# Left-side transposes moved in between matmuls at the ends of three mixers, and a sum of branches taken by quarters

**Profiler page.** How to read it: one execution, slowest core, us unless ns; L and a number is a source line. 1 busy time by engine, 2 the same in 40 slices (tenths; PEclk the granted TensorE clock), 3 DMA queues, 4 the chain that set the end, 5 groups by cost and what they waited for, 6 DMA issues and landing times.

```text
span 1760.3 us, 24860 instructions
## 1 busy us (share of the span) xinstructions
PE 1725.3 (98%) x9532; PEld 1491.2 (85%) x9532; DVE 1211.2 (69%) x1394; ACT 878.0 (50%) x1084; POOL 104.3 (6%) x153
## 2 busy tenths in 40 slices
PE   8999999999999999999899999999999999999998
PEld 7888899878888888888788888988887788778887
DVE  6766799565776686767567766886557665567666
ACT  5444575754444454446664444755337634454443
POOL 0000021120000000002600000000000100000000
PEclk9999999989999999999999999999999999999999
DMA  8555465324655555553336555454554454446552
GB/s 269 191 189 191 133 207 168 107 86 144 205 189 185 184 191 191 191 179 117 108 96 215 191 191 184 155 188 142 186 192 144 144 191 143 168 131 227 183 194 89
DMA packets 214385, 298.27 MB, mean 169 GB/s; under 512 B 12517, under 2 KB 170282, under 8 KB 214314
## 3 DMA queue, kind: packets, MB, share of 16 engines
q1 hardware_dynamic: 214250, 297.27, 51.7%
q10 hardware_dynamic: 64, 0.02, 0.0%
HBM read 296.21 MB, written 1.05 MB: 169 GB/s over the span
## 4 chain that ended last, share of the span: by engine, by line
PE 46%; DVE 3%; ACT 1%; POOL 0%; issue 0%; DMA 0%; DVEq 0%; POOLq 0%; SPq 0%; ACTq 0%
PE PS L439 13%; PE PS L340 7%; PE PS L341 7%; PE PS L445 6%; PE PS L395 4%; PE PS L359 3%; DVE wlo L323 1%; PE PS L334 1%; PE PS L336 1%; PE PS L335 1%; DVE conv_acc L1119 1%; PE PS L1993 0%; PE PS L879 0%; PE PS L728 0%; DMA raw<-in_w_in 0%
## 5 line engine op out<-in xcount | busy, mean ns | idle before, releaser
L318 ACT ACTIVATE whi<-raw 128x2048 fp32r<-128x2048 f32 (+2 forms) x286 | 535.0, 1872 | 424.3 <-PE PS L445 313.3
L323 DVE TENSOR_TENSOR wlo<-raw,whi 128x2048 fp32r<-128x2048 f32 (+2 forms) x286 | 639.5, 2239 | 143.1 <-ACT whi L318 142.7
L439 PE MATMUL PS<-XT,whi 128*128 128x512 f32 x2016 | 506.5, 394 | 3.6 <-ACT whi L781 2.3
L439 PEld LDWEIGHTS PS<-XT,whi 128*128 128x128 f32 x2016 | 368.2, 190 | 73.2 <-issue 4.4
L445 PEld LDWEIGHTS PS<-XT,wlo 128*128 128x128 f32 x2016 | 274.0, 190 | 18.9
L445 PE MATMUL PS<-XT,wlo 128*128 128x256 f32 x2016 | 280.7, 282 | 0.0
L341 PE MATMUL PS<-whi,aT 128*128 128x512 f32 x400 | 156.3, 391 | 0.0
L340 PE MATMUL PS<-whi,aT 128*128 128x512 f32 x400 | 156.2, 390 | 0.0
L340 PE MATMUL PS<-whi,XT 128*128 128x512 f32 (+2 forms) x320 | 125.3, 393 | 0.1
L341 PE MATMUL PS<-whi,XT 128*128 128x512 f32 (+2 forms) x320 | 122.1, 383 | 0.0
L623 ACT ACTIVATE aT<-ff_a 128x512 fp32r<-128x512 f32 x50 | 31.6, 631 | 171.1 <-PE PS L395 162.0
(11 more groups left out here) (428 smaller groups left out, 2262.9 us busy)
## 6 DMA issues: line engine op xcount, KB each, us to landing
raw<-in_w_in SPq DMA_DIRECT2D x112, 512.0 KB, 4.5
raw<-in_ffn_w_up SPq DMA_DIRECT2D x88, 512.0 KB, 4.4
raw<-in_ffn_w_down SPq DMA_DIRECT2D x88, 512.0 KB, 4.1
raw<-in_ffn_w_gate SPq DMA_DIRECT2D x87, 512.0 KB, 4.5
raw<-in_ssm_w_in SPq DMA_DIRECT2D x48, 512.0 KB, 4.5
raw<-in_w_ffn_in SPq DMA_DIRECT2D x44, 512.0 KB, 4.2
raw<-in_w_ffn_out SPq DMA_DIRECT2D x22, 512.0 KB, 4.2
raw<-in_ssm_w_out SPq DMA_DIRECT2D x16, 512.0 KB, 4.2
```

Of the source, the lines that this page charges most:

```text
L318: act.activation(whi[s][:, 0:size], raw[s][:, 0:size], ACT.Copy).then_inc(hi_done, 1)
L323: dve.tensor_tensor(wlo[s][:, 0:size], raw[s][:, 0:size], whi[s][:, 0:size].bitcast(FP32), ALU.subtract).then_inc(lo_done, 1)
L439: return pe.matmul(o, whi[n % SLOTS][:, sl], XT[:, k, :, :].rearrange("p a n -> p (a n)"), start=(k == 0), stop=False)
```

**Timings so far.**

- time, median of 3 runs: 1765.61 us (1765.01 to 1765.67)
- the profiled execution's own time: 1762.0 us
- its span in the profile: 1760.3 us
- mean granted clock of TensorE: 0.995
- TensorE matmul busy: 1725.3 us (98%), 9532 instructions
- VectorE busy: 1211.2 us (69%)
- ScalarE busy: 878.0 us (50%)
- GpSimd busy: 104.3 us (6%)
- DMA engines, share of the span on weights: 51.7%

**Task.**

```python
h = rmsnorm(x, g[0])
(mq, mk, mv, mo, mi, mf, dq, dk, dv, rq, rk, rv, rg, gates) = split_in(h @ w_in[l])
hm = sigmoid(mo) * head_rms(mlstm(...))          # 4 heads of 256
hd = rmsnorm(diff_attention(...), diff_subln[l]) * (1.0 - lam_init)   # 8 heads of 128
hr = silu(rg) * head_rms(retention(...))         # 4 heads of 256
gm, gd, gr = jnp.split(jax.nn.sigmoid(gates), 3, axis=-1)
y = gm * (hm @ w_mlstm_out[l]) + gd * (hd @ w_diff_out[l]) + gr * (hr @ w_ret_out[l])
y = y @ w_out[l]
x = x + rmsnorm(y, g[1])
h2 = rmsnorm(x, g[2])
a, u = jnp.split(h2 @ w_ffn_in[l], 2, axis=-1)
f = (jax.nn.silu(a) * u) @ w_ffn_out[l]
x = x + rmsnorm(f, g[3])
```

**Patch.**

- mLSTM and retention: the 16 transposes stand ahead of the fourth of the four gate blocks (`gate_chunks`) instead of behind it.
- Differential attention: eight transposes (heads 0 to 3) stand ahead of the last fill step, four (heads 4 and 5) behind the last head's values, and four (heads 6 and 7) behind the first block of the output product.
- The first block of every output product takes its high-half matmuls in two parts of two PSUM banks each; only the second part waits (`hold`) for the earlier contents of its banks to be read.
- `Y` is summed in four quarters of 256 columns; the gating product of the first two is taken by quarter. Eight of its transposes stand ahead of the first block of the `w_out` product and eight behind it. Splits and copies on ScalarE and VectorE are reordered to match.
- In `post_dve` the products by the gain and the variances stand in another order, and the variance's scaling is one instruction for both column halves.

The number of matmuls and transposes does not change.

```diff
+        def mul_out_held(pe, n, lefts, cells, hold):
+            s = n % SLOTS
+            wait_high(pe, n)
+            for part in (cells[0:2], cells[2:4]):
+                if part == cells[2:4]:
+                    pe.wait_ge(*hold)
+                for k in range(2):
+                    for t, c in part:
+                        sl = slice(k * DM + c * 512, k * DM + (c + 1) * 512)
+                        by_high(pe, psD[:, 2 * t + c, :], lefts[k][0](t), lefts[k][1](t), whi[s][:, sl], k == 0)
+            wait_block(pe, n)
+            for k in range(2):
+                for t, c in cells:
+                    sl = slice(k * DM + c * 512, k * DM + (c + 1) * 512)
+                    m = pe.matmul(psD[:, 2 * t + c, :], lefts[k][0](t), wlo[s][:, sl], start=False, stop=False)
+            m.then_inc(block_used, 1)
...
-        def left_pe(pe, S, src, ready):
-            for b in range(4):
+        def left_pe(pe, S, src, ready, blocks_of=range(4)):
+            for b in blocks_of:
                 pe.wait_ge(*ready(b))
...
-        def left_act(act, S, Xh, base=0):
-            for b in range(4):
+        def left_act(act, S, Xh, base=0, blocks_of=range(4)):
+            for b in blocks_of:
                 act.wait_ge(S["lt"], base + b + 1)
...
-        def left_dve(dve, S, Xh, Xl, base=0):
-            for b in range(4):
+        def left_dve(dve, S, Xh, Xl, base=0, blocks_of=range(4)):
+            for b in blocks_of:
                 dve.wait_ge(S["lh"], base + b + 1)
...
-        def project_pe(pe, S, n, Xh, Xl, base=0, by_tile=None, by_half=None):
+        def project_pe(pe, S, n, Xh, Xl, base, cells, hold, turn_rest=None, by_tile=None, by_half=None):
...
                         for k in (2 * b, 2 * b + 1)]
-                if by_tile and b == 3:
+                if b == 0:
+                    mul_out_held(pe, n, left, cells, hold)
+                    if turn_rest is not None:
+                        turn_rest()
+                elif by_tile and b == 3:
                     last_product(pe, n + b, left, by_tile)
                 else:
-                    mul_out(pe, n + b, 0, left, b == 0, b == 3, by_half=by_half if b == 3 else None)
+                    mul_out(pe, n + b, 0, left, False, b == 3, by_half=by_half if b == 3 else None)
...
         B = sems("b2", "in x0 e gr gcolt gcol acc tap silu cp gev vone hs yv fcp s seg w W o sq var r h "
-                       "lt lh ll dm nm de aw at atc ssq lam dtab rtab zsq zvar zr half")
+                       "lt lh ll dm nm de aw at atc ssq lam dtab rtab zsq zvar zr half y1")
...
+        def gate_chunks(pe, n, gev, turns):
+            for k in range(4):
+                if k % 2 == 0:
+                    pe.wait_ge(B["gev"], gev + k // 2)
+                if k == 3:
+                    turns()
+                mul_rows(pe, n + k, 0, 4 * (k % 2), 4, 512, [psD[:, 2 * (k // 2) + t, :] for t in range(NT)],
+                         k % 2 == 0, k % 2 == 1)
...
                 values_T(pe, h, LDV).then_inc(B["o"], 1)
-            for c in range(2):
-                pe.wait_ge(B["gev"], 1 + c)
-                chunk(pe, N["gm"] + 2 * c, c)
-            left_pe(pe, B, xn, lambda b: (B["hs"], b // 2 + 1))
-            pe.wait_ge(B["gev"], 4)
-            project_pe(pe, B, N["mlstm_out"], HTh, HTl)
+            gate_chunks(pe, N["gm"], 1, lambda: left_pe(pe, B, xn, lambda b: (B["hs"], b // 2 + 1)))
+            project_pe(pe, B, N["mlstm_out"], HTh, HTl, 0, BY_TILE, (B["gev"], 4))
...
+            def turn_heads_of(of):
+                left_pe(pe, B, xn, lambda b: (B["h"], LH + 2 * b + 2), of)
...
                         diff_scores(h)
+                if h == DH + 1:
+                    pe.wait_ge(B["dm"], DH)
+                    turn_heads_of(range(2))
                 fill_steps(pe, h)
...
                     m.then_inc(B["at"], 1)
-            left_pe(pe, B, xn, lambda b: (B["h"], LH + 2 * b + 2))
+            turn_heads_of(range(2, 3))
             pe.wait_ge(B["gev"], 6)
-            pe.wait_ge(B["cp"], 6)
-            project_pe(pe, B, N["diff_out"], HTh, HTl, 4)
+            project_pe(pe, B, N["diff_out"], HTh, HTl, 4, BY_TILE, (B["cp"], 6), lambda: turn_heads_of(range(3, 4)))
...
                 values_T(pe, h, LD, RV).then_inc(B["o"], 1)
-            for c in range(2):
-                pe.wait_ge(B["gev"], 7 + c)
-                chunk(pe, N["gr"] + 2 * c, c)
-            left_pe(pe, B, xn, lambda b: (B["hs"], 2 + b // 2 + 1))
-            pe.wait_ge(B["gev"], 10)
-            project_pe(pe, B, N["ret_out"], HTh, HTl, 8, by_half=B["half"])
-            left_pe(pe, B, Y, lambda b: (B["yv"], 3 + b // 2))
-            project_pe(pe, B, N["y_out"], HTh, HTl, 12, by_tile=BY_TILE)
+            gate_chunks(pe, N["gr"], 7, lambda: left_pe(pe, B, xn, lambda b: (B["hs"], 2 + b // 2 + 1)))
+            project_pe(pe, B, N["ret_out"], HTh, HTl, 8, BY_TILE, (B["gev"], 10), by_half=B["half"])
+            def turn_y(of):
+                left_pe(pe, B, Y, lambda b: (B["yv"], 3 + b), of)
+            turn_y(range(2))
+            project_pe(pe, B, N["y_out"], HTh, HTl, 12, BY_HALF, (B["y1"], 1), lambda: turn_y(range(2, 4)), by_tile=BY_TILE)
             turn_x(pe, 7, 0)
...
                     gate_act(act, at, N["mo"], h // 2, ACT.Sigmoid, None)
-            for c in range(2):
-                gate_act(act, at, N["gm"], c, ACT.Sigmoid, (B["hs"], c + 1))
+            gate_act(act, at, N["gm"], 0, ACT.Sigmoid, (B["hs"], 1))
+            hi_upto(act, at, N["mlstm_out"])
             left_act(act, B, HTh)
+            gate_act(act, at, N["gm"], 1, ACT.Sigmoid, (B["hs"], 2))
             hi_upto(act, at, N["mlstm_out"] + 4)
...
                     diff_squares(act, h - 2)
+            left_act(act, B, HTh, 4, range(2))
+            hi_upto(act, at, N["diff_out"] + 1)
+            retention_values(act, 1)
             diff_squares(act, DH - 1)
-            retention_values(act, 1)
-            left_act(act, B, HTh, 4)
+            left_act(act, B, HTh, 4, range(2, 3))
+            hi_upto(act, at, N["diff_out"] + 2)
+            left_act(act, B, HTh, 4, range(3, 4))
             hi_upto(act, at, N["diff_out"] + 4)
...
                     gate_act(act, at, N["rg"], h // 2, ACT.Silu, (B["yv"], 2))
-            for c in range(2):
-                gate_act(act, at, N["gr"], c, ACT.Sigmoid, (B["hs"], 2 + c + 1))
+            gate_act(act, at, N["gr"], 0, ACT.Sigmoid, (B["hs"], 3))
+            hi_upto(act, at, N["ret_out"])
             left_act(act, B, HTh, 8)
+            gate_act(act, at, N["gr"], 1, ACT.Sigmoid, (B["hs"], 4))
             hi_upto(act, at, N["ret_out"] + 4)
-            left_act(act, B, HTh, 12)
+            left_act(act, B, HTh, 12, range(2))
+            hi_upto(act, at, N["y_out"] + 2)
+            left_act(act, B, HTh, 12, range(2, 4))
             hi_upto(act, at, N["y_out"] + 5)
...
         def post_dve(dve, own, i, gain_ready, scale=None):
+            def gained(q):
+                t, c = BY_TILE[q]
+                dve.wait_ge(B["zsq"], 4 * i + q + 1)
+                return dve.tensor_tensor(xn[:, t, c * 512:(c + 1) * 512], psD[:, 2 * t + c, :],
+                                         gain_row[:, c * 512:(c + 1) * 512], ALU.mult)
+            def variance_of(t):
+                dve.wait_ge(B["zsq"], 4 * i + 2 * t + 2)
+                own.link(dve.tensor_scalar(zvar[:, t, :], zss[:, t, :], 1.0 / DM, EPS / 2, ALU.mult, ALU.add))
+                dve.tensor_tensor(var[:, t:t + 1], zvar[:, t, 0:1], zvar[:, t, 1:2], ALU.add).then_inc(B["zvar"], 1)
...
                 t, h = BY_TILE[q]
+                if q == 0:
+                    dve.wait_ge(*gain_ready)
+                    own.mark(gained(0))
+                    variance_of(0)
+                    own.link(gained(1))
+                if q == 1:
+                    own.mark(gained(2))
+                    variance_of(1)
+                if q == 3:
+                    own.link(gained(3))
                 if h == 0:
-                    dve.wait_ge(*gain_ready)
-                    for c in range(2):
-                        dve.wait_ge(B["zsq"], 4 * i + 2 * t + c + 1)
-                        own.mark(dve.tensor_scalar(zvar[:, t, c:c + 1], zss[:, t, c:c + 1], 1.0 / DM, EPS / 2,
-                                                   ALU.mult, ALU.add))
-                        if c:
-                            own.wait()
-                            dve.tensor_tensor(var[:, t:t + 1], zvar[:, t, 0:1], zvar[:, t, 1:2], ALU.add)\
-                               .then_inc(B["zvar"], 1)
-                        m = dve.tensor_tensor(xn[:, t, c * 512:(c + 1) * 512], psD[:, 2 * t + c, :],
-                                              gain_row[:, c * 512:(c + 1) * 512], ALU.mult)
-                    own.link(m)
                     dve.wait_ge(B["zr"], NT * i + t + 1)
...
             gate_out_dve(dve, 1)
-            lo_upto(dve, at, N["mlstm_out"] + 1)
```

(35 more changed lines are left out.)

**Outcome.** About level: a run takes 0.18% less time than it did.

| | before | changed |
|---|---|---|
| median | 1764.86 us (14 runs, 1762.32 to 1766.01) | 1761.12 us (14 runs, 1759.71 to 1761.81) |
| ratio | | 0.9982, 95% interval 0.9975 to 0.9990 |
| span of the profiled execution | 1760.3 us | 1759.7 us |
| TensorE matmul busy | 1725.3 us | 1728.0 us |
| ScalarE, VectorE, GpSimd busy | 878.0, 1211.2, 104.3 us | 879.1, 1212.1, 106.7 us |

The changed kernel is 0.18% faster by the ratio, about 3.2 us; the interval reaches from 1.8 to 4.4 us. The medians themselves lie 3.7 us apart, which is inside it. The two profiled spans differ by 0.6 us only, because the changed kernel's profiled execution reached the last head of mLSTM, ahead of everything that the change touches, at 1207.34 us and the other at 1205.01. Where the change acts, the timelines show this.

What follows compares the result with a forecast made beforehand. TensorE, busy for 98% of the span, was taken to bound the kernel, so only its stalls could go: 0.8 + 0.8 + 1.8 + 0.6 + 0.3 - 0.5 = 3.8 us, giving 1761.8 us, range 1760.3 to 1763.8.

Steps and rivals of the forecast that it cites:

- bet on a gain above 0.2%: Whole kernel: faster by over 0.2%, chance 0.56; within 0.2% 0.41, slower 0.03.
- mLSTM and retention: Ends of both mixers: the stall between transposes and output product, about 0.8 us in each, goes.
- Differential attention: End of that mixer: of 1.9 us of stall, mostly the last head's norm, 1.8 us is saved.
- The rival named: Differential attention and sum: splits queued behind early copies come late, tail costs 0.7; gain about 2 us; within 0.2%: 0.41.
- Sum of the branches: Before the first `w_out` matmul: of 1.9 us of stall about 1.3 stays exposed, so 0.6 us is gained.
- Norm behind the sum: Norm after the sum: one gain product leaves the path to the variance, worth 0.3 us.
- Tail: Kernel's end: the last gain product, 0.68 us, stands behind the third addition, costing about 0.5 us.

**Why the prediction was right, and where it was not.**

The forecast was 1761.8 us, from 3.8 us of savings. Measured were 1761.12 us against 1764.86, and a ratio of 0.9982 (0.9975 to 0.9990), which is 3.2 us. The direction and the size were right, for the reason given: stalls of TensorE ahead of the output products were filled. That the sum of the terms came out to the tenth (3.8 us, and in the traces, taken piece by piece between fixed points of TensorE's timeline, 4.3 less 0.5) is in part luck: the 0.3 us forecast for the norm did not come, and the other terms were together 0.3 us larger. Its bet on a gain above 0.2% is not settled: the point lies just below, and the interval spans the bound.

**Main cause.** TensorE sets this kernel's time, and it stood still where the end of a mixer waited for its left side. The change puts other matmuls into these stalls. Between the last mLSTM head and the norm behind the sum the traces show 356.3 us instead of 360.6, 4.3 us less, and both kernels repeat this in a second trace within 0.1 us. The tail gives back 0.5. With the end of differential attention put back, its part of the gain was gone; the ends of mLSTM and of retention and the sum were not put back one by one, and their parts are read from the pieces.

**mLSTM and retention: forecast 0.8 us each.** The stretch from the last mLSTM head to the next stage's feature products became 0.8 us shorter (54.15 instead of 54.96). For retention, the last block of the output product starts 116.89 us behind that stage's first feature product instead of 117.75 (1530.20 less 1413.31, against 1531.56 less 1413.81), 0.86 less. Both stalls are gone completely. But the forecast passed lightly over what carries this. It said that the hold, the wait until the gate has been read out of two of the four banks, would end before it was asked for. That is so (the reading ends at 1240.97 us, the second part begins at 1241.55), and without the hold the gain does not come: with all four banks waited for at the start, and the transposes still moved, the kernel took 1767.2 us, 0.19% more than before the change (0.09 to 0.28%), and the stretch at the end of mLSTM took 55.62 us, 0.6 to 0.7 more than before. In the old place the 16 transposes, 1.75 us, ran beside the 1.03 us in which ScalarE reads the gate out of PSUM, and ScalarE's first copy came behind that reading, 1.12 us after the first transpose instead of 0.63. Moved ahead without the hold, they left TensorE waiting 1.21 us for that reading, instead of the 0.63 us of idle time that was there before. The hold without the moved transposes was not run.

**Differential attention: forecast 1.8 us.** It was 1.97 us (151.81 instead of 153.78), the largest part. With this end alone put back, its 1.41 us wait for the last head's norm returned, the piece took 153.79 us and the whole 1762.3 us, by the ratios 0.12% more than the changed kernel, with intervals that overlap; no later piece became shorter to make up for it. The rival named, that splits of weight blocks queued behind the early copies would come late, did not occur: no wait for a split stands in the changed kernel's trace behind 1160 us.

**Sum of the branches: forecast 0.6 us.** About 0.7. The piece to the norm became 0.5 us shorter, and Y's transposes start about 0.16 us sooner behind the retention product. The exposed chain of transpose, copy and subtraction leaves 0.88 us of idle time. The forecast left about 1.3 us exposed there; 1.1 were, the 2.01 us from the first transpose to the product less 0.87 for eight transposes.

**Norm behind the sum: forecast 0.3 us, measured nothing.** This is the step that failed: that one gain product less ahead of the variance would be worth 0.3 us. Removing a gain product from the path did bring the variance 0.36 us earlier. But now an addition that reads two operands from SBUF (xn and x) runs on VectorE while GpSimd takes the power, and the power takes 0.99 us instead of 0.56. With the old order of the norm put back, the piece from Y's transposes to the norm's took 28.01 us, against 28.02. With the addition moved ahead of the variance, so that VectorE is idle beside the power, the power took 0.56 us again. A gain product, which reads one operand from PSUM and one from SBUF, had run beside the power in the old order and did not lengthen it (0.56 us). Another GpSimd instruction, on 128x384 elements, took 1.17 us beside VectorE subtractions with one operand in PSUM and 3.14 us beside a subtraction with both in SBUF, so it is not a matter of the addition as such. By the Trainium skill, page "SBUF — State Buffer", section "Who interferes with whom", a VectorE instruction with two SBUF inputs contends with a GpSimd instruction that reads SBUF, since its second input comes through a port that both share, and one with at most one SBUF input does not. The trace agrees on both sides.

**Tail: forecast a loss of 0.5 us.** It was 0.52 to 0.58: 12.69 us instead of 12.17 from the last product to the end, and 12.11 with the old order alone put back. The last gain product (0.68 us) stands behind the third addition, on the path to the last store. Here too the second power takes 0.98 us instead of 0.54. So the new order of the norm is a loss as a whole, 0.6 us; 1759.54 us were measured without it, which the runs alone can't tell from the changed kernel.

**What blurs the two first profiles.** The profiled spans of the kernel before and of the changed one differ by 0.6 us only, not by the 3.8 us of the pieces. The changed kernel's execution was 2.3 us later ahead of the change, in unchanged code: there the unchanged kernel's second trace was 1.7 us later than its first. Another 0.9 us were lost in the feed-forward part behind the norm, where the granted clock was 0.83 in the stretch of 1560 to 1580 us instead of 0.91. The unchanged kernel had 0.83 as well in its second trace, and then took 0.7 us longer there, so the change is not needed for it; the rest, 0.2 us, stays unexplained. Whether the change makes the longer low stretch more frequent stays open. It stands in one of two traces of the unchanged kernel and in all six with the change, and the mean granted clock of a run was 0.994 or more in 27 of 44 runs of the unchanged kernel, but in 2 of 24 of the changed one. If it is more frequent, up to 0.7 us of the 3.8 that the pieces show are lost by it (an estimate from the two traces of the unchanged kernel), which would bring them near the measured 3.2.

**What to carry to other kernels.**

Where the busiest engine waits for the left side of its next product, put the transposes one weight block earlier, so that the copies run beside matmuls; but ask first what the transposes had been covering in their old place. Here it was the reading out of the output banks, and only a product that starts on the banks that are already free makes the move pay. On a short chain that crosses VectorE and GpSimd, moving an instruction off the path can put another beside the small GpSimd step and lengthen it by as much. Compare pieces between fixed points of the timeline, not whole spans, where an effect is as small as the drift of the code ahead of it.

**What the runs showed of the hardware.**

- GpSimd's power on 128x1 elements took 0.54 to 0.56 us alone or beside a VectorE product with one PSUM operand, and 0.98 to 1.00 us beside a VectorE addition with two SBUF operands, without exception in eight traces. A GpSimd instruction that reads and writes 128x384 elements took 1.17 to 1.18 us beside VectorE subtractions with one PSUM operand (three traces), and 3.13 to 3.14 us beside one of 2.29 us with two SBUF operands (five traces). What waits for the power confirms its duration: from its start to VectorE's next instruction 1.03 us against 0.66.
- TensorE's granted clock fell to half (1.2 of 2.4 GHz) at about the same place behind the norm's 2.9 to 3.0 us of idle time in every trace, for 3.4 us in one trace of the unchanged kernel and for 6.8 us in its other and in all of the changed kernel and its variants. The longer stretch cost the unchanged kernel 0.7 us. The Trainium skill, page "TensorE: Matmul & The Clock Gate", section "What's actually happening", says that the monitor behind this clock runs freely and does not start anew with a kernel; lengths that differ between two runs of one kernel agree with that.
